# Decoder layer on 8 cores: first-stage units one step sooner, weight loads behind more tiles, the first norm's weight all on VectorE

**Trace summary.** How to read it: one execution, slowest core, us unless ns; L and a number is a source line. 1 busy time by engine, 2 the same in 40 slices (tenths; PEclk the granted TensorE clock), 3 DMA queues, 4 the chain that set the end, 5 groups by cost and what they waited for, 6 DMA issues and landing times.

```text
span 2745.2 us, 65591 instructions; the slowest of 8 cores (2729.0 to 2745.2 us)
## 1 busy us (share of the span) xinstructions
PE 2619.4 (95%) x24189; PEld 1966.6 (72%) x24340; DVE 1415.1 (52%) x2688; ACT 1240.5 (45%) x2263; POOL 564.1 (21%) x359
## 2 busy tenths in 40 slices
PE   3989999999999999999999899899999999999996
PEld 2867777777777787777777666588888888854442
DVE  5876666533543444456655611567767767720004
ACT  5864544345555555554444533544444444422111
POOL 2112122200110010111211066811111111124223
PEclk9999999999999999999999999999999999999998
DMA  8752233202311121132322565246444444355453
GB/s 248 240 192 92 85 101 96 93 21 81 111 60 43 65 81 51 54 96 94 103 91 64 194 229 184 78 160 211 143 151 145 149 154 154 135 188 180 170 199 141
DMA packets 83129, 351.91 MB, mean 128 GB/s; under 512 B 9856, under 2 KB 26496, under 8 KB 56576
## 3 DMA queue, kind: packets, MB, share of 16 engines
q1 hardware_dynamic: 82816, 347.70, 37.9%
HBM read 326.86 MB, written 20.81 MB: 127 GB/s over the span
## 4 chain that ended last, share of the span: by engine, by line
PE 91%; DVE 3%; issue 2%; DMA 1%; ACT 1%; SPq 1%; POOL 0%; DVEq 0%; ACTq 0%; POOLq 0%
PE ps L1030 23%; PE ps L701 20%; PE ps L711 16%; PE ps L1046 10%; PE ps L810 5%; PE ps L832 4%; PE ps L957 4%; PE ps L812 2%; PE ps L1055 1%; PE ps L839 1%; DVE sb_dacc L1438 1%; PE ps L919 1%; PE ps L937 1%; DVE sb_h L1621 1%; DMA sb_stage<-wh 1%
## 5 line engine op out<-in xcount | busy, mean ns | idle before, releaser
L1438 DVE TENSOR_TENSOR sb_dacc<-sb_P,sb_dacc 128x516 f32<-128x516 bf16 x576 | 425.5, 739 | 321.6 <-ACT sb_P L1122 212.7
L711 PE MATMUL ps<-sb_wv,sb_xnT 128*128 128x128 bf16 x7808 | 483.0, 219 | 0.4 <-ACT sb_V L1093 0.3
L711 PEld LDWEIGHTS ps<-sb_wv,sb_xnT 128*128 128x128 bf16 x7808 | 459.3, 98 | 13.8 <-issue 2.1
L701 PE MATMUL ps<-sb_xnT,sb_wk 128*128 128x512 bf16 x1838 | 443.8, 381 | 9.6 <-DVE sb_xnT L1467 2.9
L701 PEld LDWEIGHTS ps<-sb_xnT,sb_wk 128*128 128x128 bf16 x1952 | 189.5, 98 | 184.9 <-issue 8.1
L1288 ACT ACTIVATE sb_y<-sb_t,sb_convb,sb_convw 128x512 f32<-128x512 f32 x176 | 143.2, 814 | 360.5 <-DVE sb_t L1590 360.4
L810 PE MATMUL ps<-sb_q,sb_kT 128*128 128x258 bf16 (+1 forms) x1280 | 273.4, 270 | 11.9 <-ACT sb_P L1116 7.8
L1046 PE MATMUL ps<-sb_aT,sb_wd 128*128 128x512 bf16 x1207 | 264.6, 379 | 1.3
L1116 ACT ACTIVATE sb_P<-ps 128x516 bf16<-128x516 f32 x288 | 172.0, 599 | 188.8 <-PE ps L812 167.5
L832 PE MATMUL ps<-sb_P,sb_V 128*128 128x258 bf16 (+1 forms) x1280 | 243.3, 272 | 10.5 <-DVE sb_P L1408 9.5
L589 POOL TENSOR_TENSOR sb_cs<-sb_kbf,sb_cs 128x512 f32<-128x512 bf16 (+1 forms) x96 | 102.5, 1068 | 595.9 <-ACT sb_kbf L1085 595.9
(11 more groups left out here) (188 smaller groups left out, 3675.1 us busy)
## 6 DMA issues: line engine op xcount, KB each, us to landing
sb_ws<-wup SPq DMA_DIRECT2D x88, 1024.0 KB, 5.0
sb_stage<-wh SPq DMA_DIRECT2D x50, 1024.0 KB, 5.3
sb_ws<-wdn SPq DMA_DIRECT2D x64, 704.0 KB, 6.7
sb_cs<-csk SPq DMA_DIRECT2D x64, 512.0 KB, 3.6
sb_xnT<-xr SPq DMA_DIRECT2D x20, 1024.0 KB, 8.7
sb_ws<-wo SPq DMA_DIRECT2D x16, 1024.0 KB, 5.9
sb_cs<-csq SPq DMA_DIRECT2D x32, 258.0 KB, 2.7
sb_hT<-xh SPq DMA_DIRECT2D x4, 2064.0 KB, 32.8
```

The costliest lines, as they stand in the source:

```text
L701: ins = pe.matmul(ps[:, BANK[i], 0:n], lhsT=w[:, kc, :], rhs=xnT[:, kc, c0:c0 + n], start=(kc == 0), stop=(kc == KC - 1))
L711: ins = pe.matmul(ps[:, BANK[i], 128 * t:128 * t + 128], lhsT=xnT[:, kc, c0:c0 + 128], rhs=w[:, kc, :], start=(kc == 0), stop=(kc == KC - 1))
L1438: dve.tensor_tensor(out=dacc[:], in0=P[:], in1=dacc[:], op=ALU.add).then_inc(s_da, 1)
```

**Timings so far.**

| what | before |
|---|---|
| median of 3 runs | 2881.07 us |
| lowest and highest run | 2744.41, 3109.41 us |
| the profiled execution's own time | 2746.28 us |
| its span (slowest core, core 6) | 2745.2 us |
| spans of the 8 cores | 2729.0 to 2745.2 us |
| granted TensorE clock of the 8 cores | 0.989 to 0.993 |
| PE busy | 2619.4 us (95%) |
| DVE busy | 1415.1 us (52%) |
| ACT busy | 1240.5 us (45%) |

**Task.**

```python
def rmsnorm(x, g):
    xf = x.astype(jnp.float32)
    y = xf * lax.rsqrt(jnp.mean(xf * xf, axis=-1, keepdims=True) + RMS_EPS)
    return (y * g.astype(jnp.float32)).astype(x.dtype)
...
xn = rmsnorm(h, attn_norm_g[l])          # h: (2, 4096, 2048)
proj = xn @ w_in[l]                      # 2048 -> 6152 columns
qa, ka, va, qf, kf, vf, zf = jnp.split(proj, splits, axis=-1)
qa = rope(split_heads(qa, N_MOBA_HEADS), pos)
ka = rope(split_heads(ka, N_MOBA_HEADS), pos)
```

**Modification.** The units of the first stage get other steps: K and V come one step sooner, v moves from the step behind k's to the step of the next K, z comes one step sooner, Q two steps sooner, and k stays. On the queue of SP, tile 1 goes ahead of the first weight, the first two rotary tables go behind tile 3, and the next four weights go behind tiles 4, 6, 7 and 8 in place of 3, 4, 5 and 6. The norm's weight of the first four chunks, which ACT multiplied into the tile, is applied by DVE as for the other twelve.

```diff
-PRO = {NT + 4: ['T0', 'T1']}
+PRO = {NT + 3: ['T0', 'T1']}
 for _g in range(8):
-    PRO[4 * _g + 5] = ['K%d' % _g]
-    PRO[4 * _g + 6] = ['V%d' % _g] + (['G0'] if _g == 7 else [])
-    PRO[4 * _g + 7] = (['k%d' % _g] if _g < 6 else []) + ['z%d' % _g]
-    PRO[4 * _g + 8] = PRO.get(4 * _g + 8, []) + (['v%d' % _g] if _g < 6 else []) + (['Q%d' % (_g // 2)] if _g % 2 == 0 else [])
-NPRO = NT + 5
+    PRO[4 * _g + 4] = ['K%d' % _g] + (['v%d' % (_g - 1)] if 1 <= _g < 7 else [])
+    PRO[4 * _g + 5] = ['V%d' % _g] + (['G0'] if _g == 7 else [])
+    PRO[4 * _g + 6] = ['z%d' % _g] + (['Q%d' % (_g // 2)] if _g % 2 == 0 else [])
+    if _g < 6:
+        PRO[4 * _g + 7] = ['k%d' % _g]
+NPRO = NT + 4
...
+        sp_x(1)
         sp_stage(('w', 0, 0))
-        sp_x(1)
-        sp_cs(0, 0)
-        sp_cs(0, 1)
         for n in range(2, NPRO):
             if n < NT:
                 sp_x(n)
-            if n in (3, 4, 5, 6):
-                sp_stage(STG[n - 2])
+            if n == 3:
+                sp_cs(0, 0)
+                sp_cs(0, 1)
+            if n in (4, 6, 7, 8):
+                sp_stage(STG[(4, 6, 7, 8).index(n) + 1])
...
-    def act_gain(n):
...
-        for kc in range(4):
-            ins = act.activation(out=xtile(n, 0)[:, kc, :], in_=xtile(n, 0)[:, kc, :], func=AF.Copy, scale=gain(G_ATTN, kc))
-        ins.then_inc(s_xgain, 1)
...
             if n < NT:
-                act_gain(n)
                 act_rstd(n)
...
-        for kc in range(4, KC):
-            dve.scalar_tensor_tensor(out=xnT[:, kc, c0:c0 + w], in0=xtile(n, kc // 8)[:, kc % 8, :], scalar=gain(G_ATTN, kc), in1=rs[n % 2][:, 0:w], op0=ALU.mult, op1=ALU.mult)
-
-        dve.wait_ge(s_xgain, n + 1)
-        dve.tensor_tensor(out=xnT[:, 0:4, c0:c0 + w], in0=xtile(n, 0)[:, 0:4, :], in1=rs[n % 2][:, 0:w].unsqueeze(1).to_broadcast([128, 4, w]), op=ALU.mult).then_inc(s_xn, 1)
+        for kc in range(KC):
+            ins = dve.scalar_tensor_tensor(out=xnT[:, kc, c0:c0 + w], in0=xtile(n, kc // 8)[:, kc % 8, :], scalar=gain(G_ATTN, kc), in1=rs[n % 2][:, 0:w], op0=ALU.mult, op1=ALU.mult)
+        ins.then_inc(s_xn, 1)
...
-            if n == NT + 3:
+            if n == NT + 2:
                 dve_choose(0)
```

More of the change, by code:

```diff
@@ L222, in build_program @@
     s_da, s_dh, s_D = sem("prob_sums"), sem("prob_sum_half"), sem("D_psum")
-    s_xgain = sem("x_gain")
     s_hg, s_yp = sem("h3_gain"), sem("y_by_pool")
```

**Estimate beforehand.** It took the first 215 us to be bound by loads, then PE, now by a norm loop: 15 us lost, about 4 us gained in front, net about 10 us later than 2746 us; 2755 us forecast, range 2738 to 2780.

**After the run.** Change in run time: +1.2%.

The changed kernel takes 2779.36 us (median of 4 runs, 2778.90 to 2780.43): 1.0125 times the kernel before, 95% interval 1.0106 to 1.0145, or some 34 us more than its 2744 to 2746 us. The profiled execution took 2779.70 us, its span is 2778.7 us (core 0), and the granted TensorE clock of the cores is 0.982 to 0.985, where it was 0.989 to 0.993.

What follows compares the result with a forecast made beforehand.

Steps and rivals of the forecast that it cites:

- The cause it named: First stage: K needs the norm of the tile summed one step earlier, so PE waits about 3 us a group.
- the start: Ahead of K1: tiles no longer queue behind casts; K1 near 70 us instead of 77.6, real progress about 4 us.
- the loop from K1 to K6: First stage, five groups: 23.9 us a turn (8.4 + 2 + 13.5) against PE's 20.9, 15 us lost in all.
- the way from K6 to K7: End of the first stage: paced by the last tile's load, its length kept, all behind K6 about 10 us later.
- Q0 would wait for its weight: Start of the first stage: PE stalls until Q0's weight, now behind tile 8, is cast, near 62 us.
- The added work on VectorE: First stage, DVE: sixteen operations of 0.284 us make 4.5 us a tile, where it was 4.1 us.
- The edge of the loop: First stage: next tile's sums and K's permutation 1.3 us, then the rotary pass 2 us, ahead of three norms.
- the last tile's load would go on pacing the tail: End of the first stage: the last tile's load sets the pace, so the tail keeps its length.
- the new wait of about 3 us ahead of K: First stage, PE: a turn of 23.9 us against 20.9 makes PE wait about 3 us a group.
- The rival: First stage: DVE overlaps its operations better, fits PE's 20.9 us, early start stands; about 2739 us, no chance of its own.

**Why the prediction was wrong.**

The cause it named was right, its size was not: it forecast 10 us slower, and the kernel became 34 us slower. Three terms of its sum failed (K1 to K7 are the K units of head 0 in the groups 1 to 7): the start was to bring K1 7.6 us sooner and brought it 4.7 us later; the loop from K1 to K6 was to cost 15 us and cost 22.3; and the way from K6 to K7 was to cost no more than v, which comes behind K now, and cost 8.5. All three erred to the same side. That 2779 us still lies just inside the stated range, which ended at 2780, is no support for the sum.

**The main cause is the new step of K, with v behind it.** K of a group needs the norm of the tile that was summed only one step earlier. PE takes its list in order, so the sums of the next tile stand behind K and v; three norms of 4.3 us on VectorE hang on these sums, and the next K hangs on the third norm. One turn took 25.5 us in the trace, where PE's own work had set 21.0 us. With the steps alone put back, the loads and the norm left as changed, the kernel took 2745.6 and 2745.9 us, next to 2743.4 us before: the other two parts cost some 2 us by themselves, about the spread of the runs. With v alone moved ahead of K, the ratio fell from 1.0125 to 1.0067 and the turn to 22.6 us.

**The start, the largest error (12.3 us).** The prediction had K1 at 70 us; it began at 82.4 us. It knew that Q0 would wait for its weight to about 62 us, but it let the norms run on in that time. They did not: the cosines of K0 stood behind that cast on GpSimd, and VectorE stood 21.6 us for these, so the norms of tiles 5, 6 and 7 were done from 68 to 82 us, after the cast (65.6 us). Moving these cosines ahead of the casts did not cure it: the ratio stayed at 1.0122, as on the slowest core Q0's weight then came at 74.3 us. On two cores it came at 64.1 and 64.2 us, and there K1 started near 75 us. With the loads in their old order the ratio was 1.0120. So no run that touched the start alone gave its part of the 34 us back; what the start would be worth on all cores stays open.

**The loop, 23.9 us a turn forecast, 25.5 us measured (7 us).** The prediction lost 15 us from K1 to K6; the traces differ by 127.5 - 105.2 = 22.3 us there. The norms were even shorter than counted, 12.7 us for three against 13.5. Two things were left out. One is TensorE's clock: on the traced core four of the five K's that open a turn stood behind idle times of 2.8 to 6.3 us, ran at a mean granted clock of 0.65 to 0.69, in part at 1.2 instead of 2.4 GHz, and took 5.2 to 5.4 us instead of 3.6. The Trainium skill (TensorE: Matmul & The Clock Gate, Part 1) says that the clock has these two levels and that an idle engine falls to the lower; the rows agree that it falls behind idle times. They don't show which idle time brings it: with the loads in their old order one K took 3.6 us at full clock behind 3.07 us of idle PE and another 5.3 us behind 2.80. The other thing is the rotary pass of Q, which stands on VectorE ahead of the third norm in every second turn, 1.1 us each: the turn from K2 to K3 took 24.8 us although its K ran at full clock.

**The added work on VectorE.** The prediction counted 0.4 us a norm for it, and that size was right; inside the loop it counts three times a turn. With four chunks' weight back on ScalarE the kernel took 2763.2 to 2765.5 us (ratio 1.0076), some 13 us less than with the whole change. On the mean of the eight cores K7 came 10.7 us sooner then; three norms in the start, in each of the five turns and ahead of K7 make 21 x 0.4 = 8.4 us of that by estimate, and what is left was not separated.

**The edge of the loop.** The prediction put K's permutation and rotary pass in the loop. They are in it, but they do not close it: with the rotary pass moved behind one more norm the ratio was still 1.0113, and VectorE then stood 5.95 us for the root of the next tile's sums, where it had stood 6.3 us for the permutation.

**That the last tile's load would go on pacing the tail failed (5 us).** From K6 to K7 it took 16.8 us before and 25.3 us after, 8.5 us more, of which the prediction had counted v's 3.6. K6 comes one tile sooner in the order now, so the same loop runs once more and takes the place of the load: the last tile is normed by VectorE from 230.3 to 234.6 us, behind the rotary pass of Q3, and PE stands 8.1 us for it.

**What was right.** The work added to VectorE (0.4 us a tile), the new wait of about 3 us ahead of K, that Q0 would stall PE, and the side on which the time would end. The rival, VectorE fitting into PE's 20.9 us, did not come: it was busy only 75% of the turn, and yet its three norms, 12.7 us of the turn, lay in the loop that set the length.

What stays open: with v ahead of K the kernel is still 18 us behind. Its chain shows PE waiting for the squares of the next tile in the step that holds z alone, and K7 for its norm; which of the moved units would give how much back was not tried.

**What to carry to other kernels.**

When a unit is moved one step sooner, follow the loop that it closes through all the in-order engines, and count what stands in front of its next input on each: an engine that is busy 75% of the time can still set the period. Put work that needs nothing new in front of the unit that has to wait, not behind it. Where PE gets new idle times of a few microseconds, expect some of the matmuls behind them at the lower clock: here one to four of the five K's from K1 to K5, depending on the core.

**What the runs showed of the hardware that was not expected.**

GpSimd and VectorE held each other up, and which of the two waited varied. The cosines of Q0 (128x258) took 7.46 us while VectorE ran 32 scalar_tensor_tensor operations in 8.48 us, and 0.68 us where it stood idle (in the run with K0's cosines ahead of the casts); there a cast of 128x2048 that began at 48.45 us, inside a run of VectorE from 46.57 to 55.06 us, took 8.35 us instead of 1.9 and ended at 56.80 us. In the run with v ahead of K it went the other way (timeline):

```profile
66.34 8.90 DVE L1454 SCALAR_TENSOR_TENSOR sb_xnT<-sb_xnT,sb_gains,sb_rs 128x128 bf16<-128x128 f32 x32
```

```profile
67.73 0.80 POOL L590 TENSOR_TENSOR sb_cs<-sb_kbf,sb_cs 128x258 f32<-128x258 bf16 x1 [2.96 <-ACT sb_kbf L1086]
```

The same cosines took 0.80 us inside the run, and the run took 8.90 us instead of 8.48: one of its operations lasted 0.77 us, where the others last 0.34. In these operations of VectorE both the tile and the root are read from SBUF. The Trainium skill (SBUF — State Buffer, Who interferes with whom) says that a VectorE instruction with two SBUF inputs and a GpSimd instruction that reads SBUF exclude each other, and that whoever issues second blocks until the first is done. The traces agree that they interfere, but where GpSimd waited it was to about the end of the run of 32 instructions, not of one of 0.27 us; what lets it in or keeps it out was not tried.
